# Encoder layer on 8 cores: the first output tile in two halves, its rows and those of the second tile loaded during the last attention pair

**Profiler page.** How to read it: one execution, slowest core, us unless ns; L and a number is a source line. 1 busy time by engine, 2 the same in 40 slices (tenths; PEclk the granted TensorE clock), 3 DMA queues, 4 the chain that set the end, 5 groups by cost and what they waited for, 6 DMA issues and landing times.

```text
span 1030.2 us, 21046 instructions; the slowest of 8 cores (1017.7 to 1030.2 us)
## 1 busy us (share of the span) xinstructions
PE 963.9 (94%) x8506; PEld 808.3 (78%) x8506; DVE 447.3 (43%) x1376; ACT 440.1 (43%) x980; POOL 176.1 (17%) x239
## 2 busy tenths in 40 slices
PE   4999999999999999999999999998898898967898
PEld 2888888888888888888887778987676776756686
DVE  3733222232322323223663441224675676756771
ACT  5533323233332323322674553224675676854330
POOL 0000000000000000000023423225446556610000
PEclk9999999999999999999999999998998999987999
DMA  8664553645624444256876656547886878767742
GB/s 237 187 157 132 137 146 85 162 127 149 172 78 139 123 125 137 77 139 173 249 218 216 217 197 190 143 133 208 240 231 165 243 224 234 193 170 226 228 157 70
DMA packets 131852, 175.93 MB, mean 171 GB/s; under 512 B 12075, under 2 KB 95083, under 8 KB 131756
## 3 DMA queue, kind: packets, MB, share of 16 engines
q1 hardware_dynamic: 124844, 153.62, 52.9%
q0 software_dynamic: 6912, 20.98, 6.9%
HBM read 123.65 MB, written 50.91 MB: 169 GB/s over the span
## 4 chain that ended last, share of the span: by engine, by line
PE 85%; DVE 5%; DMA 4%; issue 3%; ACT 2%; SPq 0%; DVEq 0%
PE p_ps L618 55%; PE a_ps_o L1437 8%; PE a_ps_s L1398 6%; PE out_ps_y L1652 6%; PE a_ps_t L1416 4%; PE p_ps_f L665 3%; PE p_ps_t L635 2%; PE p_ps_f L649 1%; DVE p_x_lo L919 1%; DMA p_stage<-w_in 1%; ACT p_x_hi L754 1%; DVE p_w_lo L969 1%; DMA out_o<-scratch_o 1%; DMA p_x_t<-x_t 1%; DMA out_four<-scratch_four 1%
## 5 line engine op out<-in xcount | busy, mean ns | idle before, releaser
L618 PE MATMUL p_ps<-p_w_hi,p_x_hi 128*128 128x512 f32 (+1 forms) x1016 | 369.9, 364 | 14.4 <-DVE p_w_lo L969 13.1
L618 PE MATMUL p_ps<-p_w_lo,p_x_hi 128*128 128x512 f32 (+1 forms) x1016 | 363.4, 358 | 0.0
L618 PE MATMUL p_ps<-p_w_hi,p_x_lo 128*128 128x512 f32 (+1 forms) x1016 | 363.3, 358 | 0.0
L618 PEld LDWEIGHTS p_ps<-p_w_hi,p_x_hi 128*128 128x128 f32 x1016 | 192.5, 189 | 47.6 <-issue 17.8
L618 PEld LDWEIGHTS p_ps<-p_w_hi,p_x_lo 128*128 128x128 f32 x1016 | 192.3, 189 | 28.7
L618 PEld LDWEIGHTS p_ps<-p_w_lo,p_x_hi 128*128 128x128 f32 x1016 | 192.6, 190 | 26.0
L1461 ACT ACTIVATE a_p<-a_p,a_o 128x192 f32<-128x192 f32 (+1 forms) x276 | 102.4, 441 | 36.5 <-DVE a_o L1507 35.8
L932 DVE TENSOR_REDUCE p_sums<-p_head_rows 128x12 f32<-128x768 f32 x30 | 28.6, 953 | 188.7 <-ACT p_head_rows L767 188.5
L767 ACT ACTIVATE p_head_rows<-p_ps 128x512 f32<-128x512 f32 (+1 forms) x58 | 28.5, 491 | 187.2 <-PE p_ps L618 187.2
L919 DVE TENSOR_TENSOR p_x_lo<-p_x_t,p_x_hi 128x1024 fp32r<-128x1024 f32 x39 | 47.7, 1223 | 136.9 <-ACT p_x_hi L754 136.7
L411 POOL DMA_DIRECT2D p_f_rows<-scratch_u x32 | 16.4, 522 | 505.4 <-DMA scratch_u<-p_u 491.8
(11 more groups left out here) (130 smaller groups left out, 1157.8 us busy)
## 6 DMA issues: line engine op xcount, KB each, us to landing
p_x_t<-x_t SPq DMA_DIRECT2D x39, 512.0 KB, 5.1
p_x_rows<-x_rows SPq DMA_DIRECT2D x39, 512.0 KB, 5.9
p_stage<-w_in SPq DMA_DIRECT2D x18, 512.0 KB, 7.6
a_k<-scratch_k SPq DMA_DIRECT2D x24, 360.0 KB, 7.6
scratch_k<-p_head_rows SPq DMA_DIRECT2D x22, 384.0 KB, 3.5
scratch_g<-p_g_out POOLq DMA_DIRECT2D x32, 256.0 KB, 3.3
out_o<-scratch_o SPq DMA_DIRECT2D x18, 396.0 KB, 6.8
a_v_low<-scratch_v SPq DMA_DIRECT2D x12, 520.0 KB
```

What stands on the lines that cost most here:

```text
L618: ins = pe.matmul(bank(c, j)[:, 0:WIDTH[c]], a[s][:, k, :], b[c][:, k, :], start=(k == 0 and n == 0), stop=(k == KC - 1 and n == 2))
```

**Old kernel.**

| what | value |
|---|---|
| median of 3 runs | 1030.31 us (1028.61 to 1046.49) |
| profiled execution | 1031.99 us; span of its slowest core 1030.2 us |
| spans of the 8 cores | 1017.7 to 1030.2 us |
| mean granted TensorE clock of the slowest core | 0.977 of full |
| TensorE busy, 920 to 940 us | 6.86 of 20 us, granted clock 0.57 |
| TensorE busy, 960 to 980 us | 16.62 of 20 us, granted clock 0.91 |
| 48 products in a row at full clock (chain, from 985.13 us) | 11.21 us |
| DMA share, 880 to 900 and 900 to 920 us | 0.70 and 0.48 |

**Task.**

```python
def encoder_layer(x, norm_g, w_in, q_g, k_g, rel_bias, w_four, w_out):
    h = rmsnorm(x, norm_g)                    # x: (B, S, 1024)
    q, k, v, g_attn, u, g_four = split(h @ w_in)
    q, k = rmsnorm per head                   # 12 heads of 64
    for window, dil in ((128, 1), (512, 4), (2048, 16)):
        o, lse = dilated_window_attention(q, k, v, rel_bias, window, dil)
    wts = softmax(stack(lses), axis=patterns)
    attn = sum over patterns(wts * o) * silu(g_attn)           # 768 columns
    four = (Re FFT2(u) @ w_four per group) * silu(g_four)      # 256 columns
    return x + concat([attn, four]) @ w_out                    # 1024 x 1024
```

**Modification.** Tile 0 is mixed in two parts (4 of 6 pairs of heads, then the other 2 and the Fourier columns), turned in two halves, split in two halves and multiplied in four quarters. The outputs of pairs 0 to 4, the gates and the Fourier rows of tiles 0 and 1 are loaded during the last pair; the last rows of dilation 1 are copied from SBUF by GpSimd. Three sets of row buffers take turns instead of two. VectorE and ScalarE split tile t+1 before they mix tile t+2, and the additions of x come behind that mix. During attention, V of dilation 16 for the next pair is issued in two portions while dilation 4 is worked on, instead of right behind the steps of dilation 16.

```diff
@@ attention, SyncE
             for pair in range(PAIRS):
...
+                else:
+                    for d in range(n_d):
+                        sp.wait_ge(stored[d], 16 * n_stores[d] * pair)
+                    load_first_tile(0)
...
-                    if pair + 1 == PAIRS:
-                        load_first_tile(d)
+                    if pair + 1 == PAIRS and d == 0:
+                        for i in range(1, n_d):
+                            sp.wait_ge(packed[i], PAIRS)
+                        load_first_tile(1)
+                    if pair + 1 == PAIRS and d == 1:
+                        sp.wait_ge(stored[0], 16 * n_stores[0] * PAIRS)
+                        for t in range(2):
+                            load_first_outputs(t, 0, slice(pair, PAIRS))
                     if pair + 1 < PAIRS:
                         load_bias(pair + 1, d)
+                    if pair + 1 < PAIRS and d == 0:
+                        for i in range(2):
+                            sp.wait_ge(scored, end + GROUP_STEPS + 1 + i)
+                            load_values(pair + 1, 0, slice(2 * i, 2 * i + 2))
+                    elif pair + 1 < PAIRS:
                         load_values(pair + 1, d)
...
+            def load_first_gates(t):
+                at = slice(t * P, (t + 1) * P)
+                sp.dma_start(first_gate[t][:], dram["gate"][at, :]).then_inc(core.first_in[t], 16)
+                sp.dma_start(first_four[t][:], dram["four"][at, :]).then_inc(core.first_in[t], 16)
+
+            def load_first_tile(t):
+                load_first_gates(t)
+                for d in range(n_d):
+                    load_first_outputs(t, d, slice(0, PAIRS - 1))
@@ combine, GpSimd
+            pool.wait_ge(*core.first_rows_copied)
+            for t in range(2):
+                pool.tensor_copy(o[t][:, n_d - 1, PAIRS - 1, :], core.last_o[:, t, :]).then_inc(rows_copied[t], 1)
@@ combine, SyncE
-                if not early(t):
-                    sp.wait_ge(mix_done, t - 1)
+                if t >= 3:
+                    sp.wait_ge(mix_done, t - 2)
@@ combine, TensorE
+            def first_step():
+                front, back = range(KC // 2), range(KC // 2, KC)
+                pe.wait_ge(mix_half, 1)
+                turn(0, 0, range(1))
+                pe.wait_ge(*core.w_split)
+                for outputs_copied, n in core.outputs_copied:
+                    pe.wait_ge(outputs_copied, n)
+                pe.wait_ge(lo_done, 1)
+                product(0, 0, 0, front)
+                pe.wait_ge(mix_done, 1)
+                turn(0, 0, range(1, 2))
+                product(0, 0, 1, front)
+                pe.wait_ge(lo_done, 2)
+                product(0, 0, 0, back)
+                turn(1, 1)
+                product(0, 0, 1, back)
@@ combine, VectorE
                 if not late(t):
                     shares(t + 2, s)
-                    mixed(t + 2, s)
-                add_x(t, s, 0)
                 if not last(t) and t:
                     split(t + 1, 1 - s)
+                if not late(t):
+                    mixed(t + 2, s, whole, acc_done, mix_done)
+                add_x(t, s, 0)
                 add_x(t, s, 1)
 
             shares(0, 0)
-            mixed(0, 0)
-            dve.wait_ge(acc_done, 1)
+            mixed(0, 0, (0, front), acc_half, mix_half)
+            dve.tensor_tensor(mix[0][:, DA:], four[0][:], gate[0][:, DA:], ALU.mult).then_inc(mix_half, 1)
+            dve.wait_ge(mix_half, 2)
+            mixed(0, 0, (front, PAIRS), acc_done, mix_done)
+            split(0, 0, range(1))
             shares(1, 1)
-            split(0, 0)
-            mixed(1, 1)
+            split(0, 0, range(1, 2))
+            mixed(1, 1, whole, acc_done, mix_done)
             split(1, 1)
```

More of the change, by code:

```diff
@@ L156, in __init__ @@
     def __init__(self, nc, io):
-        self.nc, self.io, self.keep = nc, io, ExitStack()
+        self.nc, self.io, self.keep, self.taken = nc, io, ExitStack(), 0
     def sb(self, stack, name, shape, dt=F32):
+        self.taken += -(-math.prod(shape[1:]) // 8) * 8
         return stack.enter_context(self.nc.sbuf_tensor(name, shape, dt))
@@ L180, in build @@
         core.first_o = core.sb(core.keep, "out_o0", [P, len(DILS), PAIRS, OW])
-        core.first_in = core.sem("first_in")
+        core.first_in = [core.sem(f"first_in{i}") for i in range(2)]
         attention(core)
@@ L1134, in last_stores, with gates, second_tile @@
     return [(to[0:pairs * P].rearrange("(u i) c -> i u c", i=P)[:, units, :], o[:, units, :])]
+def gates(core, stack, i, stage="out"):
+    return core.sb(stack, f"{stage}_gate{i}", [P, D]), core.sb(stack, f"{stage}_four{i}", [P, DF])
+def second_tile(core, stack, stage="out"):
+    return core.sb(stack, stage + "_o1st", [P, len(DILS), PAIRS, OW]), *gates(core, stack, 1, stage)
 def attention(core):
@@ L1154, in attention @@
     pair_of = lambda q: q // PAIR_STEPS
+    core.taken = 0
     with ExitStack() as st:
@@ L1158, in attention @@
         gap = sb("gap", [P, 2 * KC * WIDTH[3] - n_d * PAIRS * OW - BLOCKS[4] * HD - D // 2])
+        core.below = core.taken
+        with ExitStack() as place:
+            second = second_tile(core, place, "next")
+        core.taken = core.below
         k_t = sb("k", [P, WIN])
@@ L1174, in attention @@
         w_raw.append(sb("w_raw1", [P, D // 2]))
+        core.height = core.taken
+        first_gate, first_four = (list(x) for x in zip(gates(core, st, 0, "next"), second[1:]))
+        first_o = [core.first_o, second[0]]
+        core.first_tiles = first_o, first_gate, first_four
         ps_s = [[core.ps(st, f"a_ps_s{i}{e}") for e in range(2)] for i in range(2)]
@@ L1203, in load_bias, with load_values @@
                     sp.dma_start(raw[half * HD:(half + 1) * HD, :, RAW_AT[DILS[d]]:RAW_AT[DILS[d]] + n], have).then_inc(raw_in[d], 16)
-            def load_values(pair, d):
-                for to, have in value_loads(dram, pair, d, v_low[d], v_high[d]):
+            def load_values(pair, d, part=slice(None)):
+                for to, have in value_loads(dram, pair, d, v_low[d], v_high[d])[part]:
                     sp.dma_start(to, have).then_inc(v_in[d], 16)
@@ L1235, in _, with load_first_outputs @@
                 load_values(0, d)
[L1236 to L1246, removed]
+            def load_first_outputs(t, d, pairs):
+                sp.dma_start(first_o[t][:, d, pairs, :],
+                             dram["o"][d, pairs, t * P:(t + 1) * P, :].rearrange("a p c -> p a c")).then_inc(core.first_in[t], 16)
+            def load_first_gates(t):
[6 more added lines that the diff above has]
+                    load_first_outputs(t, d, slice(0, PAIRS - 1))
             core.load_first_outputs = load_first_outputs
@@ L1253, in _ @@
                     load_queries(pair + 1)
+                else:
+                    for d in range(n_d):
+                        sp.wait_ge(stored[d], 16 * n_stores[d] * pair)
+                    load_first_tile(0)
+                if pair + 1 < PAIRS:
                     for d in range(1, n_d):
@@ L1286, in attention @@
         core.outputs_copied = [(o_copied[e], STEPS // 2) for e in range(2)]
+        core.biased = (biased, turns_before[STEPS])
+        core.last_o, core.first_rows_copied = o[-1], (o_copied[0], (STEPS - GROUP_STEPS) // 2 + 1)
         @block.gpsimd
@@ L1548, in combine @@
     S = lambda n: core.sem("out_" + n)
-    rows_in, x_in, mix_done = [S("rows_in0"), S("rows_in1")], [S("x_in0"), S("x_in1")], S("mix_done")
+    rows_in, x_in, mix_done = [S(f"rows_in{i}") for i in range(3)], [S("x_in0"), S("x_in1")], S("mix_done")
     shift_done, exp_done, share_done, acc_done = S("shift_done"), S("exp_done"), S("share_done"), S("acc_done")
+    acc_half, mix_half, rows_copied = S("acc_half"), S("mix_half"), [S(f"rows_copied{i}") for i in range(2)]
     t_done, hi_done, lo_done = S("t_done"), S("hi_done"), S("lo_done")
@@ L1558, in combine @@
     last = lambda t: t == OWN_TILES - 1
+    loads_before = lambda t: LOADS * (len(range(t % 3, t + 1, 3)) - (t % 3 < 2))
     def tiles(step):
@@ L1566, in combine @@
         w_hi, w_lo = core.w_hi, core.w_lo
[L1567 to L1572, removed]
+        x = [sb("x0", [P, D])]
+        under = sb("under", [P, core.below - core.taken])
+        held = second_tile(core, st)
+        third = sb("o2", [P, n_d, PAIRS, OW]), *gates(core, st, 2)
+        x.append(sb("x1", [P, D]))
         acc, term = sb("acc", [P, DA]), [sb(f"term{i}", [P, DA]) for i in range(2)]
@@ L1577, in combine @@
         y = [sb(f"y{i}", [P, D]) for i in range(2)]
+        above = sb("above", [P, core.height - core.taken])
+        held = held, gates(core, st, 0)
+        o, gate, four = ([*x, y] for x, y in zip(core.first_tiles, third))
+        least, shift, weight, part = (sb(n, [P, n_d, NH]) for n in ("least", "shift", "weight", "part"))
+        total, inv = sb("total", [P, NH]), sb("inv", [P, NH])
         ps_t = [core.ps(st, f"out_ps_t{i}") for i in range(4)]
```

(126 more changed lines are left out.)

**Predicted.** Apart from TensorE's idle waits and low clock, the output stage was taken as bound by TensorE. Savings of 3.9 us in the head and tile 0 plus 4.7 later, about 8.6 us, gave 1021.5 us, range 1015 to 1027.

**After the run.** The edit saved 0.67% of the run time.

The changed kernel takes 0.9933 of the time before (95% interval 0.9908 to 0.9957): 1030.31 x 0.9933 is about 1023.4 us, 6.9 us less, where 8.8 us less was forecast. The interval means 4.4 to 9.5 us less. In the plain medians of 19 runs each (1037.39 us, and 1035.18 us before) this is hidden by runs in which the cores of a die had a lower clock; the raw median also lies above the forecast range of 1015 to 1027 us, while 1023.4 us lies inside it. The profile shown here is of a second run of the same kernel (profiled execution 1027.79 us).

The account below looks back on a forecast made before the run.

Parts of the forecast that it names:

- The head of the output stage: Before TensorE's first product of the output stage: four places get shorter, so that product starts 6.4 us earlier, near 928.7 us.
- rows that no longer have to be waited for: Start of tile 0: it starts about 1.5 us earlier, and gate and Fourier rows already there save 1.9 us.
- the halves: Tile 0: mixing fewer columns before the first turn saves 1.7 us, turning and splitting one half 1.3; about 2.5 comes back.
- the wait for the low half of a later tile: Tile 2: third buffer and earlier mix remove a 3.4 us wait and 1.8 us of low clock; half a microsecond stays.
- the moved loads: Last pair of attention: some 1.5 MB more is loaded there, with no cost for it in the sum.
- the way to end slower: Attention: added loads delay TensorE, issue waits grow by over 10 us, time near 1033 us; chance 0.02 of over 2% slower.
- V later: Attention: loading V of dilation 16 later is priced at nothing, as six steps remain before it is used.

**Why the prediction was right in direction and too large.**

The main cause of the 6.9 us: the gates and Fourier rows of the first two output tiles and the outputs of the second are in SBUF when attention ends, like most outputs of the first already before. With these rows loaded behind attention again, and all else changed, the stretch (from the last attention matmul to the end of the last product, mean of 8 cores) goes back from 98.2 to 105.7 us (before: 105.3), and the time from 0.9931 to 0.9967 of before. With these early rows alone, and the last rows copied inside SBUF, the stretch is 100.1 us. Net of what they cost inside attention, the mean core (the mean span of the 8 cores over a kernel's runs) keeps 1.7 of its 6.2 us without them, and they alone bring 2.7. The parts, from kernels that differ in one or two of them:

| part | us | read from |
|---|---|---|
| early rows, behind attention | -5.2 | stretch 105.3 to 100.1 us |
| early rows, inside attention | +2.5 | mean core 2.7 us less, so 2.5 of the 5.2 lost |
| third row buffer and new order | -2.2 | stretch 100.1 to 97.9 us, tile 0 unsplit in both; V of dilation 16 differs too, but is loaded ahead of the stretch |
| tile 0 in two halves | +0.3 | stretch 97.9 to 98.2 us; mean core +1.0 |
| V of dilation 16 later | -1.1 | mean core 1017.4 to 1016.3 us |

They add up to -5.7 us; the mean core went down by 6.2 us (1022.5 to 1016.3). Each part is good to 0.5 to 1.3 us, by the scatter of cores and runs.

- **The head of the output stage, right as a sum, by luck.** Forecast: the first product comes 6.4 us earlier. Measured: 16.6 to 10.2 us behind attention, 6.4 us. Two errors cancel in it: the forecast gave 3.4 us to rows that no longer have to be waited for and 3.0 us to the halves, but with tile 0 unsplit the first product comes only 1.7 us later (11.9 us), so the rows gave 4.7 us.
- **The halves, nearly right.** Forecast: about 2.5 us comes back inside tile 0, so 0.5 us is left of the 3.0. Measured: 1.7 us at the start, 2.0 us back by the last product (88.0 us from first to last product, 86.0 with tile 0 unsplit). The halves gained nothing.
- **A step that failed, by its size: the wait for the low half of a later tile.** The mechanism was right: with third buffer and new order this wait is gone. Forecast: 4.7 us, from a wait of 3.4 us and 1.8 us of low clock behind it. These were the numbers of one core, the slowest; on the other seven the wait was 1.3 to 2.7 us. From first to last product that core took 91.0 us before, the mean of the 8 was 88.8. Third buffer and new order together take 2.2 us from the stretch.
- **The step that failed by its mechanism: the moved loads had no price.** The forecast named them only as the way to end slower (over 10 us) and put nothing for them into the sum. They cost about 2.5 us. It also took them for some 1.5 MB; by the sizes of the loads it is 2.3 MB, and the last pair moved 7.0 MB per core instead of 4.7. That pair took 28.3 us before and 30.0 with the rows loaded late; in the four traces with early rows it takes 30.6 to 33.0 us, with 212 to 224 GB/s against 163 to 166, and TensorE waits 2.6 to 4.3 us in it instead of 0.8 to 1.9. Taking back the loads' place alone brings the changed kernel from 33.0 to 30.0 us there.
- **V later, forecast at nothing.** It gave 1.1 us of mean core, about one and a half times the error of such a difference in these runs. A second account, the change of the mean core less that of the stretch, puts it nearer 2 us: ahead of the stretch 2.5 us are lost in both kernels with early rows and V at its old place, 0.9 and 0.3 us in the two with early rows and later V; with late rows and later V 2.0 us are gained (each good to about 1 us). By this account, which no run tests by itself, later V pays back most of what the early rows cost inside attention.

The waits in which that cost lies are those that the profile calls "issue". Its DMA list has a queue called "instruction" (67 packets, 1.10 MB, 16 KB each). Of TensorE's issue waits over 0.5 us in the attention of the changed kernel, 108 on the 8 cores, 103 end 2.1 to 2.9 us after a packet of this queue started; of moments taken at random 13% do. And 107 of the 108 stand, to within 3, whole multiples of 256 apart in the count of TensorE's matmuls and weight loads. The other five traces show the same. So TensorE waits there for its next instructions. In the last pair there are 4 such waits on the 8 cores before, 9 with late rows, and 15 to 24 with early ones. The Trainium skill, page "Runtime: NRT & Kernel Launch", section "Instruction fetch mechanics", says that the sequencer fetches its instructions through a DMA queue of its own, mostly hidden. The trace agrees on the queue; hidden the fetch is not, as these waits take 18 us per core of 209 us of attention. No run changed the fetch itself, and why it comes too late more often beside more loads is not shown.

**What to carry to other kernels.**

When rows are loaded ahead into a stage that looks as if it had room (a DMA share of 0.48 to 0.70 here), put a price on them in that stage: here 2.5 of the 5.2 us that early rows alone gained behind it went back, at least in part in short waits of TensorE for its instructions. If a wait is called "issue" and has no partner, see whether such waits stand a fixed number of instructions apart and behind packets of the queue "instruction". Read a stall that a change is to remove on all cores, not on the slowest: the slowest is partly slowest because its stalls were the worst. Count for a tile cut in halves what its second half costs: here the first product came 1.7 us earlier and the last gained nothing.

**What was not expected of the hardware.**

TensorE's waits of the kind "issue" are large and uneven: attention of one and the same kernel took 200.1 to 219.2 us on the 8 cores of one execution, with 12.3 to 25.3 us of such waits. In the last pair there were more of them in the kernels whose DMA engines moved more there. And a shorter idle time did not spare the low clock: after 13.3 us of idling, a turn and 2.0 us of idling the products of the kernel before began 0.43 us apart at a granted clock of 0.50 (935.1 to 937.8 us, the 1.2 GHz level), against 0.234 us at 1.00, the 2.4 GHz level; after 6.7 us of idling, half a turn and 2.2 us of idling in the changed kernel they began 0.43 us apart at 0.50 as well (934.5 to 938.0 us).
